# Exchanging two accumulator pairs from the attention stage to the last projection, and moving one sigmoid and one scaling in the instruction order

**Profile.** The page is one execution under the profiler, slowest core; times in us unless marked ns, Lnnn a source line. Parts: engine busy times, 40 slices in busy tenths (PEclk is TensorE's granted clock), DMA queues, the critical chain, the costliest instruction groups (busy, mean ns, idle before and its releaser), DMA issues.

```text
span 1934.1 us, 28955 instructions
## 1 busy us (share of the span) xinstructions
PE 1918.0 (99%) x10258; PEld 1630.2 (84%) x10258; DVE 1264.0 (65%) x1534; ACT 1083.7 (56%) x1474; POOL 34.4 (2%) x79
## 2 busy tenths in 40 slices
PE   9999999999999999999999999999999999999998
PEld 7888888888887878888888888888888888888886
DVE  6777788777868974544444555766766767745444
ACT  6567766677657764444344444666666666534443
POOL 1000000000000100000000000000000000000000
PEclk9999999999999999999999999999999999999999
DMA  7666666656655437666666565666666666665554
GB/s 244 189 192 177 196 190 192 191 171 196 200 153 138 132 127 213 194 192 194 193 193 195 175 229 191 201 184 186 194 191 190 187 186 191 188 200 193 192 193 141
DMA packets 294839, 361.53 MB, mean 187 GB/s; under 512 B 13104, under 2 KB 217968, under 8 KB 293360
## 3 DMA queue, kind: packets, MB, share of 16 engines
q1 hardware_dynamic: 294768, 360.59, 60.8%
HBM read 358.38 MB, written 2.16 MB: 186 GB/s over the span
## 4 chain that ended last, share of the span: by engine, by line
PE 98%; DVE 1%; ACT 1%; issue 0%; DMA 0%; DVEq 0%; SPq 0%; POOLq 0%; POOL 0%; ACTq 0%
PE ps L1405 35%; PE ps L1407 18%; PE ps L1390 14%; PE ps L1392 13%; PE ps L1391 13%; PE ps L1598 1%; PE ps L1526 1%; PE ps L1539 1%; PE ps L1550 0%; PE ps L1599 0%; PE ps L1587 0%; PE ps L1442 0%; DMA raw<-w_in 0%; ACT hi L449 0%; PE ps L1477 0%
## 5 line engine op out<-in xcount | busy, mean ns | idle before, releaser
L870 DVE TENSOR_TENSOR lo<-raw,hi 128x1024 fp32r<-128x1024 f32 x656 | 799.6, 1224 | 525.5 <-ACT hi L449 518.5
L1405 PE MATMUL ps<-uHL,hi 128*128 128x512 f32 x2944 | 1034.8, 396 | 0.3 <-ACT sgs L666 0.3
L449 ACT ACTIVATE hi<-raw 128x1024 fp32r<-128x1024 f32 x656 | 686.8, 1055 | 514.1 <-PE ps L1392 382.5
L1407 PE MATMUL ps<-uHL,lo 128*128 128x256 f32 x2944 | 823.7, 280 | 0.0
L1405 PEld LDWEIGHTS ps<-uHL,hi 128*128 128x128 f32 x2944 | 551.7, 187 | 130.6 <-issue 5.0
L1407 PEld LDWEIGHTS ps<-uHL,lo 128*128 128x128 f32 x2944 | 555.9, 189 | 0.0
L1392 PE MATMUL ps<-hi,aL 128*128 128x512 f32 x384 | 149.5, 389 | 0.0
L1392 PE MATMUL ps<-hi,hL 128*128 128x512 f32 x352 | 136.9, 389 | 0.0
L1391 PE MATMUL ps<-lo,hH 128*128 128x512 f32 x352 | 136.9, 389 | 0.0
L1390 PE MATMUL ps<-hi,hH 128*128 128x512 f32 x352 | 136.9, 389 | 0.0
L454 ACT ACTIVATE hb<-ps 128x512 f32<-128x512 f32 x92 | 54.7, 595 | 121.5 <-PE ps L1407 121.5
(11 more groups left out here) (195 smaller groups left out, 1654.7 us busy)
## 6 DMA issues: line engine op xcount, KB each, us to landing
raw<-w_in SPq DMA_DIRECT2D x265, 512.0 KB, 4.2
raw<-w_ffn_in SPq DMA_DIRECT2D x176, 512.0 KB, 3.8
raw<-w_ffn_out SPq DMA_DIRECT2D x88, 512.0 KB, 4.4
raw<-w_ssm_out SPq DMA_DIRECT2D x64, 512.0 KB, 4.4
raw<-w_attn_out SPq DMA_DIRECT2D x32, 512.0 KB, 4.3
raw<-w_o SPq DMA_DIRECT2D x32, 512.0 KB, 4.3
rows_b<-cum_rows SPq DMA_DIRECT2D x8, 1024.0 KB, 6.7
x_tok<-x SPq DMA_DIRECT2D x8, 256.0 KB, 6.5
```

The costliest lines, as they stand in the source:

```text
L449: act.activation(hi[:, s % SLOTS, :], raw[:, s % SLOTS, :], ACT.Copy).then_inc(hi_ready, 1)
L870: ve.tensor_tensor(lo[:, s % SLOTS, :], raw[:, s % SLOTS, :], hi[:, s % SLOTS, :].bitcast(F32), ALU.subtract).then_inc(lo_ready, 1)
L1405: pe.matmul(ps[:, pair + c, :], w_hi, uHL[:, kk].rearrange("p a n -> p (a n)"), start=kk == 0, stop=False)
L1407: last = pe.matmul(ps[:, pair + c, 0:SEQ], w_lo, uHL[:, kk, 0, :], start=False, stop=kk == k - 1)
```

**Starting point.**

| what | value |
|---|---|
| time before, median of 3 runs | 1935.86 us |
| lowest and highest of the 3 | 1935.41 and 1938.1 us |
| the profiled execution's own time | 1935.83 us |
| span of the profiled execution | 1934.1 us |
| TensorE (PE) busy in the span | 1918.0 us, 99% |
| VectorE (DVE) busy | 1264.0 us, 65% |
| ScalarE (ACT) busy | 1083.7 us, 56% |
| share of TensorE in the chain that ended last | 98% |
| granted TensorE clock, mean | 0.999 |
| 16 DMA queues' packets on the main queue | 60.8% of the span |

**Reference program.**

```python
def token_mixer(u, ...):
    z, xbc, dt_raw, q, k, v, gate_logits = jnp.split(u @ w_in, IN_SPLITS, axis=-1)
    ...                                   # convolution, SSD scan, y = y + d_skip * xh
    y = y * jax.nn.silu(z)                # in 8 groups
    y = y * lax.rsqrt(jnp.mean(y * y, axis=-1, keepdims=True) + NORM_EPS)
    y_ssm = (y.reshape(b, s, D_INNER) * ssm_norm_w) @ w_ssm_out
    y_attn = sliding_window_attention(q, k, v, attn_sinks) @ w_attn_out
    g_ssm, g_attn = jnp.split(jax.nn.sigmoid(gate_logits), N_BRANCH, axis=-1)
    return (g_ssm * y_ssm + g_attn * y_attn) @ w_o

def reference(x, ...):
    h = x + token_mixer(rms_norm(x, attn_norm_w), ...)
    h = h + conv_ffn(rms_norm(h, ffn_norm_w), ...)
    return rms_norm(h, final_norm_w)
```

**Change tried.** From the query units on to the first panel of `w_o`, every block that was accumulated in pair A is accumulated in B and the reverse; the readers and the waits follow. The stage before (X) and the stage behind (panels, feed-forward) keep their pairs. So at both seams the rule changes by which TensorE begins: the first query block (now B) waits for no gate, the fifth query unit (now A) waits for the sigmoid; the first panel (A) waits for the last gate's sigmoid, the second (B) for the last merge product. Beside that, ScalarE does the sigmoid of the last X gate behind the high part of query unit 3 instead of unit 0, and VectorE does `ssd_scale` of the last group behind the low part of unit 3 instead of unit 1. No instruction is added or taken away.

```diff
@@ -82,7 +82,7 @@
 J_X = J_G + 5 * G // 2
 J_Q = J_X + 1
 J_M = J_Q + KVH - 1
-J_OA, J_OB = J_M + 2 * M_IT, J_M
+J_OA, J_OB = J_M, J_M + 2 * M_IT
 
 
 H_G = 1
@@ -428,10 +428,10 @@
             q_scaled_in(0, A, J_X + 1)
             q_scaled_in(1, B, J_X + 1)
             with po.Fori(1, KVH) as h:
-                q_scaled_in(0, A, h + J_Q)
+                q_scaled_in(0, B, h + J_Q)
                 po.wait_ge(scores_done, h * 4)
                 k_static(h)
-                q_scaled_in(1, B, h + J_Q)
+                q_scaled_in(1, A, h + J_Q)
                 po.wait_ge(pv_done, h * 4)
                 v_static(h)
             root(2)
@@ -680,8 +680,8 @@
                 ssd_side(G - 1, u, 13)
 
             def q_second(h):
-                act.wait_ge(pair_free[A], h + J_Q)
-                half_keep(B, h * Q_UN + U_Q)
+                act.wait_ge(pair_free[B], h + J_Q)
+                half_keep(A, h * Q_UN + U_Q)
 
             def q_block(h, body, older=True):
 
@@ -690,12 +690,12 @@
                     if u == 2 and older:
                         q_second(h)
                     if u == 6:
-                        act.wait_ge(pair_free[B], h + J_Q)
-                        half_keep(A, h * Q_UN + (U_Q + 4))
+                        act.wait_ge(pair_free[A if older else B], h + J_Q)
+                        half_keep(B, h * Q_UN + (U_Q + 4))
                     body(u)
 
             def first_head(u):
-                if u == 0:
+                if u == 3:
                     gate(sgs, A, U_X + X_UN, sgs_ready)
                 if u == 7:
                     act.wait_ge(y_kept, G)
@@ -716,11 +716,11 @@
             def merge_gates(d, u):
 
                 if u == 26:
-                    gate(sga, B, d + (U_M + 24), sga_ready)
+                    gate(sga, A, d + (U_M + 24), sga_ready)
 
             def next_gate(d, u):
                 if u == 2:
-                    gate(sgs, B, d + U_M, sgs_ready)
+                    gate(sgs, A, d + U_M, sgs_ready)
 
             def attn_hi(i):
 
@@ -1180,12 +1180,12 @@
             def q_first(h, u):
                 if u == 6:
                     ve.wait_ge(scores_done, h * 4 + 2)
-                    halves(qT[:, 0:2, :], A, h * 2 + (H_Q + 1))
+                    halves(qT[:, 0:2, :], B, h * 2 + (H_Q + 1))
 
             def q_rest(h, u):
                 if u == 2:
                     ve.wait_ge(scores_done, h * 4)
-                    halves(qT[:, 2:4, :], B, h * 2 + H_Q)
+                    halves(qT[:, 2:4, :], A, h * 2 + H_Q)
 
             def branch_lo(n, dst, src, h):
 
@@ -1195,7 +1195,7 @@
             for u in range(Q_UN):
                 att_first(0, u, older=False)
                 lo_of(U_Q + u, 0)
-                if u == 1:
+                if u == 3:
                     ssd_scale(G - 1)
                 q_first(0, u)
                 att_side(0, u, older=False)
@@ -1214,13 +1214,13 @@
                 if u == 18:
                     ve.wait_ge(unit_used, d + (U_M + 16))
                     ve.wait_ge(sgs_ready, m * TT + TT)
-                    ve.tensor_tensor(mraw[:, :, ds(m * W5, W5)], ps[:, A:A + 2, :], sgs[:], ALU.mult) \
-                        .then_inc(pair_free[A], 1)
+                    ve.tensor_tensor(mraw[:, :, ds(m * W5, W5)], ps[:, B:B + 2, :], sgs[:], ALU.mult) \
+                        .then_inc(pair_free[B], 1)
 
             def merge_attn(m, done):
                 ve.wait_ge(unit_used, done)
                 ve.wait_ge(sga_ready, m * TT + TT)
-                ve.tensor_tensor(sga[:], ps[:, A:A + 2, :], sga[:], ALU.mult).then_inc(pair_free[A], 1)
+                ve.tensor_tensor(sga[:], ps[:, B:B + 2, :], sga[:], ALU.mult).then_inc(pair_free[B], 1)
                 ve.drain()
                 ve.tensor_tensor(mraw[:, :, ds(m * W5, W5)], mraw[:, :, ds(m * W5, W5)], sga[:], ALU.add) \
                     .then_inc(merged, 1)
@@ -1673,36 +1673,36 @@
                     turn_root(G - 1)
             for u in range(Q_UN):
                 att_before(0, u, older=False)
-                if u == 0:
+                if u == 4:
                     pe.wait_ge(sgs_ready, TT)
-                quarter(U_Q + u - u % 4, 0, u % 4, (A, B)[u // 4], J_Q)
+                quarter(U_Q + u - u % 4, 0, u % 4, (B, A)[u // 4], J_Q)
             with pe.Fori(1, KVH - 1) as h:
                 for u in range(Q_UN):
                     att_before(h, u)
-                    quarter(U_Q + u - u % 4, h * Q_UN, u % 4, (A, B)[u // 4], h + J_Q)
+                    quarter(U_Q + u - u % 4, h * Q_UN, u % 4, (B, A)[u // 4], h + J_Q)
 
             SSM, ATT = (aHs, aL[:, 0:NSM, :]), (aHa, aL[:, NSM:NA, :])
 
             def merge(d, m, u, first=False):
 
                 if u == 0:
-                    job(A, m * 2 + J_M)
+                    job(B, m * 2 + J_M)
                 if u == 16 and first:
-                    job(B, J_M)
+                    job(A, J_M)
                 elif u == 16:
                     pe.wait_ge(sgs_ready, m * TT + TT)
                 if u == 24:
-                    job(A, m * 2 + (J_M + 1))
+                    job(B, m * 2 + (J_M + 1))
                 if u == 32:
                     pe.wait_ge(sga_ready, m * TT + TT)
                 if u < 16:
-                    eighth(U_M, d, u, A, SSM, NSM)
+                    eighth(U_M, d, u, B, SSM, NSM)
                 elif u < 24:
-                    eighth(U_M + 16, d, u - 16, B)
+                    eighth(U_M + 16, d, u - 16, A)
                 elif u < 32:
-                    eighth(U_M + 24, d, u - 24, A, ATT)
+                    eighth(U_M + 24, d, u - 24, B, ATT)
                 else:
-                    eighth(U_M + 32, d, u - 32, B)
+                    eighth(U_M + 32, d, u - 32, A)
 
             for u in range(M_UN):
                 if u < 16:
@@ -1745,9 +1745,9 @@
 
             for j in range(4):
                 if j == 0:
-                    job(A, J_OA)
+                    pe.wait_ge(sga_ready, TT * M_IT)
                 elif j == 1:
-                    pe.wait_ge(sga_ready, TT * M_IT)
+                    job(B, J_OB)
                 else:
                     pe.wait_ge(panel_added, j - 1)
                 for u in range(8):
```

**Forecast.** TensorE was taken to bound the kernel throughout, so only its idle time could change: waits of 0.3 + 1.3 + 0.6 + 1.3 = 3.5 us plus some refill gave 1935.9 - 3.7 = 1932.2 us, range 1931.2 to 1934.2.

**Effect.** New time over old: 0.9979, so close to no change.

The changed kernel takes 1931.89 us (median of 15 runs), beside 1936.08 us for the kernel before in the same series: a ratio of 0.9979 with a 95% interval of 0.9972 to 0.9986, so 4.1 us less (2.7 to 5.4, the ratio times 1936.08). One of the 15 runs took 9705.5 us, which nothing on record explains; the ratio leaves it out, and the other fourteen lie between 1931.18 and 1934.14 us. The profiled execution took 1931.42 us, its span is 1929.7 us against 1934.1.

A forecast was written before the change was run, and what follows sets the result against it.

The forecast's parts named there:

- Only TensorE's idle time can change: Whole kernel: TensorE is busy for 99% of the span and no product is added or dropped, so only its waits can shrink.
- ScalarE's stand before the sigmoid: First seam: ScalarE stands 6.25 us before the sigmoid; without units 1 and 2 queuing behind it, first logits start about 5 us earlier.
- The wait of 0.6 us one step later: First seam, attention output: TensorE's 0.6 us wait probably goes, since that step's inputs come about 3 us earlier.
- A table load of 1.28 us on either side of the sigmoid fits into the slack: First seam, ScalarE after unit 3's copy: loads of 1.28 us around 1.27 us of sigmoids, ready about 581.5, probabilities near 585.
- The second panel needs the merge product long after it is done: Second seam: the first panel's 1.3 us wait goes; the second panel needs pair B eight units later, long after the merge product.
- The sum, 3.5 us of listed waits and about 0.2 us of refill: Both seams: waits of 0.3, 1.3, 0.6 and 1.3 us go, plus about 0.1 us of refill at some: 1932.2 us.
- Nothing behind limits TensorE: After the removed waits: nothing else, weights included, was expected to hold TensorE up and take the gain back.
- A slower outcome near 1938 us, if the logits stayed late: First seam: moved gate, two loads and scaling delay late logits by 5.5 us, less 1.6 and 1.3; slower by over 0.2%: 0.05.

**Why the prediction was right about the mechanism and short on the size.**

The main cause of the gain: TensorE, busy for 99% of the span, was freed of four waits at two places. At the first place, where the last gate block meets the queries, its work comes 2.94 us earlier, of which 0.43 us were lost again in the following stretch, so that 2.51 us stay; at the second, the first `w_o` panel, 1.64 us went, and nothing behind it took them back. The sum of 4.15 us, between the same instructions of the two traces, fits the measured 4.2 us (1936.08 to 1931.89 us, ratio 0.9979, interval 0.9972 to 0.9986).

- *Only TensorE's idle time can change.* Right: its instructions are the same, and from the transposes of the last merged block to the end the two traces take 822.80 and 822.82 us.
- *At the first place ScalarE's stand before the sigmoid delays the copies of units 1 to 3, and with them the logits; moving the sigmoid frees them.* Right, and close in time: the logits were to start near 578 us and started at 577.77 (582.72 before), the first exponentials near 581.5 (581.37), the probabilities near 585 (584.89), TensorE to want them near 587 (586.95). The wait of 0.6 us one step later was to go "probably", and went: the copy of the attention output that it waited for starts 4.2 us earlier (597.54 before, 593.38 after), where about 3 us were forecast. The Trainium skill, in "PSUM — Partial Sum Buffer", section "Engine vs sequencer instructions", says that the queues of ScalarE and VectorE are strictly first in, first out; the trace agrees, with 6.25 us in which ScalarE stood idle and the copies behind the sigmoid did not start.
- *A table load of 1.28 us on either side of the sigmoid fits into the slack.* Right: both now lie between unit 3's copy and the first exponentials (577.49 and 580.07 us). The Trainium skill, in "ScalarE: Activation LUTs", section "What ACT_TABLE_LOAD costs", gives about 1283 ns for the load and about 1380 ns for a drain, 2.66 us in all for a switch. The trace agrees with 1283 ns for the load and has no time for the drain: the first load ends at 578.77 us, the sigmoid starts at 578.79.
- *The second panel needs the merge product long after it is done.* Right: no wait of TensorE is left there. With pair B's wait put back on the first panel alone the kernel took 1933.37 us instead of 1931.89 (the kernel before took 1935.83 us beside the one and 1936.08 us beside the other), and the place 6.89 us instead of 5.24, as long as before the change.
- *The sum, 3.5 us of listed waits and about 0.2 us of refill.* This is the step that was short: at the two places 4.58 us went (2.94 and 1.64), not 3.7. The list counts TensorE idle from the modelled end of the last matmul (0.39 us long at 512 columns), but undisturbed ones start every 0.23 us, so a wait costs the distance of two starts less the usual one. Counted so against the changed kernel, the wait for the sigmoid cost 0.36 us (listed 0.28), that for the first probabilities 1.42 (1.26), that for the attention output 0.77 (0.61) and that at the panel 1.48 (1.32; the starts are 1103.99 and 1105.70). Two short waits at the first place are not listed at all, 0.11 us before the second scores and 0.28 us before the third transposes of probabilities, and behind the panel's wait 0.16 us went in slower first matmuls (the second is 0.33 us behind the first instead of 0.23).
- *Nothing behind limits TensorE.* Right but for 0.43 us: over the next nine attention steps behind the first place (from one transpose of probabilities to the next) the changed kernel is about 0.05 us slower in each, without a listed wait. The cause is open. That 1932.2 us came so near to 1931.89 is in part luck, as these 0.43 us hide half of the 0.9 us by which the sum was short.
- *A slower outcome near 1938 us, if the logits stayed late.* It did not come, as the logits started 4.95 us earlier. Its own sum, 1935.9 + 5.5 - 1.6 - 1.3, gives 1938.5.
- *Chances.* The prediction gave 0.42 to a gain over 0.2% and 0.53 to a change within 0.2%. The measured 0.21%, interval 0.14 to 0.28%, lies on that border; 1931.89 us lies in the range of 1931.2 to 1934.2.

What the prediction didn't say is that at the first place neither part works alone. With the pairs exchanged but the sigmoid and the scaling in their old places the kernel took 1934.27 us: TensorE, no longer held by the sigmoid, waits 0.4 us longer for logits that are as late as ever, and only the panel's 1.64 us is won. With the two moves but the old pairs it took 1936.81 us, no gain (ratio 1.0002, 0.9993 to 1.0011): the sigmoid comes later, and TensorE stands 2.7 us before it. The exchange makes the sigmoid's result unneeded for four units, and the later place makes use of that. The scaling's move is not part of the cause: with it alone put back the kernel took 1932.0 us, with no wait at either place. Whether the scaling's move would help while the sigmoid stays in its old place was not tried.

**What to carry to other kernels.**

At a join between two stages, look at which accumulator the new stage begins in: if it begins in the one that was just filled, its first matmul waits for the read-out, and the reading engine is pushed to do that first, ahead of the work that the next steps need. Begin in the other accumulator and move the read-out back by the units won; one without the other may gain nothing. Size a wait of a pipelined engine by the distance between the starts of the instructions around it, compared with an undisturbed stretch, since the idle times that the profile lists come out smaller (four waits here: 3.5 us listed, 4.0 us by the starts), and look behind it for short waits that the list leaves out.

**What the runs showed of the hardware beyond that.**

A stand of TensorE can cost more than its own length. With the moves made but not the exchange, TensorE stood 2.7 us before the sigmoid in the traced execution, and the granted clock then fell to half (0.50 from 582 to 584 us, which is 1.2 of 2.4 GHz); the 512-column matmuls took 0.63 us in that stretch instead of 0.39 to 0.40, and the next 16 pairs of matmuls and what lies between took 1.34 us longer than undisturbed. In the same trace a wait of 2.4 us at 10 us was followed by such a fall too (0.50 from 12 to 14 us). Waits of 1.3 us before the change, at 589 and at 1106 us, were followed by none, and neither was one of 2.2 us at 10 us in the changed kernel (granted clock 1.00 in the stretches behind them). So a wait that is lengthened to save others elsewhere may have to be counted with that too; that it happens in every execution is not shown, as the shortest run of the same kernel took 1935.44 us and the traced one 1938.8.
